# Hybrid attention and pooling block on eight cores: another order of the first weight units and of their loads

**Profiler page.** How to read it: one execution, slowest core, us unless ns; L and a number is a source line. 1 busy time by engine, 2 the same in 40 slices (tenths; PEclk the granted TensorE clock), 3 DMA queues, 4 the chain that set the end, 5 groups by cost and what they waited for, 6 DMA issues and landing times.

```text
span 342.8 us, 5616 instructions; the slowest of 8 cores (338.4 to 342.8 us)
## 1 busy us (share of the span) xinstructions
PE 328.2 (96%) x2225; PEld 304.4 (89%) x2225; DVE 223.9 (65%) x315; ACT 184.8 (54%) x333; POOL 59.6 (17%) x59
## 2 busy tenths in 40 slices
PE   4999999999999999999999999999999999999990
PEld 2799998889999999999999999999988888888890
DVE  0897955499677658485785859876856545555511
ACT  2887665663653733826647476664544363345412
POOL 0000587300000040042084502000000020020300
PEclk9999999999999999999999999999999999999997
DMA  6999974008687195365253534747776755746055
GB/s 166 343 332 309 317 226 170 7 0 181 201 294 246 63 270 176 109 170 154 108 185 124 184 113 139 210 157 256 204 217 201 226 188 184 236 164 214 0 122 122
DMA packets 19770, 62.46 MB, mean 182 GB/s; under 512 B 2720, under 2 KB 3488, under 8 KB 19616
## 3 DMA queue, kind: packets, MB, share of 16 engines
q1 hardware_dynamic: 19312, 61.83, 58.0%
q10 hardware_dynamic: 432, 0.27, 0.5%
HBM read 60.00 MB, written 2.10 MB: 181 GB/s over the span
## 4 chain that ended last, share of the span: by engine, by line
PE 78%; DVE 6%; DMA 5%; issue 4%; POOL 3%; ACT 2%; ACTq 0%; POOLq 0%; DVEq 0%
PE ps L1063 23%; PE ps L1064 23%; PE ps L1065 23%; DMA raw<-in_weights 3%; DVE wl L765 2%; DMA xt<-in_x_t 2%; PE ps L1200 1%; PE ps L1211 1%; PE ps L1213 1%; POOL sq_sum L436 1%; PE ps L1199 1%; ACT wh L502 1%; PE ps L1110 1%; PE ps L1113 1%; PE ps L1116 1%
## 5 line engine op out<-in xcount | busy, mean ns | idle before, releaser
L765 DVE TENSOR_TENSOR wl<-raw,wh 128x1024 fp32r<-128x1024 f32 x72 | 93.6, 1304 | 56.2 <-ACT wh L502 56.0
L1063 PE MATMUL ps<-act_h,wl 128*128 128x256 f32 (+1 forms) x384 | 110.1, 287 | 0.0
L502 ACT ACTIVATE wh<-raw 128x1024 fp32r<-128x1024 f32 (+1 forms) x76 | 77.7, 1037 | 59.4 <-DMA raw<-in_weights 36.6
L1065 PE MATMUL ps<-act_l,wh 128*128 128x256 f32 (+1 forms) x384 | 109.2, 284 | 0.0
L1064 PE MATMUL ps<-act_h,wh 128*128 128x256 f32 (+1 forms) x384 | 109.1, 284 | 0.0
L1063 PEld LDWEIGHTS ps<-act_h,wl 128*128 128x128 f32 x384 | 73.2, 191 | 0.2
L1064 PEld LDWEIGHTS ps<-act_h,wh 128*128 128x128 f32 x384 | 73.3, 191 | 0.0
L1065 PEld LDWEIGHTS ps<-act_l,wh 128*128 128x128 f32 x384 | 73.2, 191 | 0.0
L1063 PE MATMUL ps<-wh,act_l 128*128 128x512 f32 (+1 forms) x104 | 35.6, 342 | 0.0
L1064 PE MATMUL ps<-wh,act_h 128*128 128x512 f32 (+1 forms) x104 | 35.4, 341 | 0.0
L1065 PE MATMUL ps<-wl,act_h 128*128 128x512 f32 (+1 forms) x104 | 35.4, 341 | 0.0
(11 more groups left out here) (151 smaller groups left out, 522.7 us busy)
## 6 DMA issues: line engine op xcount, KB each, us to landing
raw<-in_weights SPq DMA_DIRECT2D x88, 512.0 KB, 4.6
h<-in_weights SPq DMA_DIRECT2D x12, 512.0 KB, 11.2
h<-in_x_own SPq DMA_DIRECT2D x4, 512.0 KB, 7.0
out<-h SPq DMA_DIRECT2D x8, 256.0 KB, 4.3
xt<-in_x_t SPq DMA_DIRECT2D x6, 256.0 KB, 12.8
raw<-in_weights SPq DMA_DIRECT2D x4, 256.0 KB, 6.1
halo_t<-in_x_halo_t SPq DMA_DIRECT2D x4, 256.0 KB, 12.6
fg<-in_fgain SPq DMA_DIRECT2D x1, 1024.0 KB, 7.7
```

Of the source, the lines that this page charges most:

```text
L502: return nc.scalar.activation(dst, src, ACT.Copy, scale=scale)
L765: tt(split_slot(n, wl, xw_l), raw_buf(n), split_slot(n, wh, xw_h).bitcast(F32), ALU.subtract).then_inc(w_low, 1)
L1063: mm(out_ap, x_l, y_h, start=first, stop=False)
L1065: return mm(out_ap, x_h, y_l, start=False, stop=last)
```

**Old kernel.**

| | before |
|---|---|
| median of 3 runs | 343.66 us (343.54 to 343.93) |
| the profiled execution | 344.65 us |
| its span, slowest core (all cores) | 342.8 us (338.4 to 342.8) |
| TensorE busy | 328.2 us (96%) |
| TensorE weight loads busy | 304.4 us (89%) |
| VectorE busy | 223.9 us (65%) |
| ScalarE busy | 184.8 us (54%) |
| moved by DMA | 62.46 MB, mean 182 GB/s |

**Computes.**

```python
h_n = rms_norm(h, norm_gain)                 # h: meta tokens, then the 2048 frames, D_MODEL = 2048
proj = h_n @ w_in                            # [q 1024 | k 128 | v 128 | g_attn 1024 | u_pool 1024 | g_pool 1024]
a = swa_sink_attention(rope(q), rope(k), v, sinks)      # 16 heads of 64, two key and value heads, chunks of 64
p = multiscale_pool(u_pool, pool_w, pool_scale)         # trailing means over 2, 4, 8, 16 tokens, then products
h = h + concat([a * silu(g_attn), p * silu(g_pool)]) @ w_out
out = rms_norm(h, final_norm_gain)                      # meta tokens dropped, float32 throughout
```

**Change tried.** The list begins with one unit of q block 0 and one of q block 1 for the same input tiles 0 and 1. All loads of the first two units are issued on the SP queue, in the order in which they are used; the ACT queue issues the gain alone. TensorE and ScalarE go through input tile 0 for both units, then through input tile 1. The sums of q block 1 stand in banks 5 and 7, and the row of reciprocal roots goes through bank 6. The places of some of the work between units move by one or two units.

```diff
     for i in range(KV_UNITS):
         s += [("q", 0, 2 * i), ("q", 0, 2 * i + 1), ("kv", 0, i)]
-    s += [("q", 1, i) for i in range(Q_UNITS)]
+    s.insert(1, ("q", 1, 0))
+    s += [("q", 1, i) for i in range(1, Q_UNITS)]
...
-AT_Q1, AT_OUT = AT["q", 1, 0], AT["out", 0, 0]
+AT_Q1, AT_OUT = AT["q", 1, 1], AT["out", 0, 0]
+Q_BANKS = ((0, 1), (5, 7))
...
-SQUARES_AT = [6 + i for i in range(KT // 2)]
+SQUARES_AT = [7 + i for i in range(KT // 2)]
 RSTD_AT = AT_Q1 + 2
 RSTD_ROW_AT = AT_Q1 + 4
-K_AT = AT_Q1 + 11
-Q_AT = (AT_Q1 + 9, AT_Q1 + 14)
-SCORES_AT = (29, 36, 44, 53)
+K_AT = AT_Q1 + 10
+Q_AT = (AT_Q1 + 9, AT_Q1 + 15)
+SCORES_AT = (30, 36, 44, 53)
...
-            for n in range(FIRST):
-                for half in range(2):
-                    k, cols = 2 * n + half, ts(half, BANK)
-                    sp.dma_start(raw_buf(n)[:, cols], weights[n, :, cols]).then_inc(w_first[k], 16)
-                    if k >= FIRST_X_ACT:
-                        sp.dma_start(xt[:, k, :], x_t[n, :, half, :]).then_inc(x_first[k], 16)
+            for k in range(2):
+                sp.dma_start(xt[:, k, :], x_t[0, :, k, :]).then_inc(x_first[k], 16)
+                for n in range(FIRST):
+                    sp.dma_start(raw_buf(n)[:, ts(k, BANK)], weights[n, :, ts(k, BANK)]
+                                 ).then_inc(w_first[FIRST * k + n], 16)
...
-                    copy(q_tok[:, t, ts(g, BANK)], ps[:, t, :]).then_inc(q_evac, 1)
+                    copy(q_tok[:, t, ts(g, BANK)], ps[:, Q_BANKS[g][t], :]).then_inc(q_evac, 1)
...
             act.dma_start(gain_c[:], gain).then_inc(gain_in, 16)
-            for k in range(FIRST_X_ACT):
-                n, half = divmod(k, 2)
-                act.dma_start(xt[:, k, :], x_t[n, :, half, :]).then_inc(x_first[k], 16)
             act.wait_ge(zeroed, 1)
             nc.scalar.activation(fin[:, 0, 0:1], half_c[:, 0:1], ACT.Exp)
-            for n in range(FIRST):
-                split(n)
+            act.wait_ge(gain_in, 16)
+            for k in range(2):
+                input_high(k)
+                for n in range(FIRST):
+                    act.wait_ge(w_first[FIRST * k + n], 16)
+                    cols = ts(k, BANK)
+                    copy(wh[:, n, cols], raw_buf(n)[:, cols]).then_inc((half_high, w_high)[k], 1)
...
-            for k in range(2 * FIRST):
-                n, half = divmod(k, 2)
-                dve.wait_ge((half_high, w_high)[half], n + 1)
-                cols = ts(half, BANK)
-                tt(wl[:, n, cols], raw_buf(n)[:, cols], wh[:, n, cols].bitcast(F32), ALU.subtract
-                   ).then_inc((half_low, w_low)[half], 1)
+            for k in range(2):
                 input_low(k)
+                for n in range(FIRST):
+                    dve.wait_ge((half_high, w_high)[k], n + 1)
+                    cols = ts(k, BANK)
+                    tt(wl[:, n, cols], raw_buf(n)[:, cols], wh[:, n, cols].bitcast(F32), ALU.subtract
+                       ).then_inc((half_low, w_low)[k], 1)
...
+            def first_units():
+
+                for k in range(2):
+                    for n in range(FIRST):
+                        u_h, u_l = unit(n, BANK)
+                        outs = [(ps[:, bank, :], t) for t, bank in enumerate(Q_BANKS[n])]
+                        pe.wait_ge(x_hi, k + 1)
+                        pe.wait_ge((half_high, w_high)[k], n + 1)
+                        for o, t in outs:
+                            mm(o, own(act_h)(k, t), u_h[:, k, :], start=k == 0, stop=False)
+                        pe.wait_ge(x_lo, k + 1)
+                        for o, t in outs:
+                            mm(o, own(act_l)(k, t), u_h[:, k, :], start=False, stop=False)
+                        pe.wait_ge((half_low, w_low)[k], n + 1)
+                        for o, t in outs:
+                            last = mm(o, own(act_h)(k, t), u_l[:, k, :], start=False, stop=False)
+                        if k == 1:
+                            last.then_inc(unit_done, 1)
...
                 if i == 0 and m < 2:
-                    pe.wait_ge(q_evac, TILES + m + 1)
+                    pe.wait_ge(q_evac, m + 1)
```

More of the change, by code:

```diff
@@ L188 @@
 FIRST = 2
-FIRST_X_ACT = 2
 WARM_UP = 4
@@ L294, in build @@
             sem("gain_in"), sem("const_in"), sem("zeroed"), sem("ident_ready"), sem("h_in"))
-        x_first = [sem(f"x_first{k}") for k in range(2 * FIRST)]
+        x_first = [sem(f"x_first{k}") for k in range(2)]
         w_first = [sem(f"w_first{k}") for k in range(2 * FIRST)]
@@ L526, in input_high @@
             def input_high(k):
-                if k < 2 * FIRST:
+                if k < 2:
                     act.wait_ge(x_first[k], 16)
@@ L674, in _ @@
             act.dma_start(gain_c[:], gain).then_inc(gain_in, 16)
-            for k in range(FIRST_X_ACT):
-                n, half = divmod(k, 2)
-                act.dma_start(xt[:, k, :], x_t[n, :, half, :]).then_inc(x_first[k], 16)
             act.wait_ge(zeroed, 1)
             nc.scalar.activation(fin[:, 0, 0:1], half_c[:, 0:1], ACT.Exp)
-            for n in range(FIRST):
-                split(n)
+            act.wait_ge(gain_in, 16)
[5 more added lines that the diff above has]
+                    copy(wh[:, n, cols], raw_buf(n)[:, cols]).then_inc((half_high, w_high)[k], 1)
             for n in range(UNITS):
-                if n == AT_Q1 + Q_UNITS:
+                if n == AT["q", 1, Q_UNITS - 1] + 1:
                     queries(1)
@@ L700, in _ @@
                     act.wait_ge(rstd_tp, 1)
-                    copy(rstd_row[:], ps[:, 5, U0:COLS]).then_inc(rstd_ev, 1)
+                    copy(rstd_row[:], ps[:, 6, P + U0:P + COLS]).then_inc(rstd_ev, 1)
                 if n == RSTD_AT + 2:
@@ L965, in _ @@
             dve.wait_ge(gain_in, 16)
-            for k in range(2 * FIRST):
-                n, half = divmod(k, 2)
-                dve.wait_ge((half_high, w_high)[half], n + 1)
-                cols = ts(half, BANK)
-                tt(wl[:, n, cols], raw_buf(n)[:, cols], wh[:, n, cols].bitcast(F32), ALU.subtract
-                   ).then_inc((half_low, w_low)[half], 1)
-                input_low(k)
+            for k in range(2):
+                input_low(k)
+                for n in range(FIRST):
[3 more added lines that the diff above has]
+                       ).then_inc((half_low, w_low)[k], 1)
             for n in range(UNITS):
@@ L1167, in queries @@
                     pe.wait_ge(kv_evac, 1 + TILES)
-                    pe.wait_ge(rstd_ev, 1)
+                    pe.wait_ge(q_evac, 2 * TILES)
                 else:
@@ L1180, in keys @@
                 pe.wait_ge(ident_ready, 1)
+                pe.wait_ge(rstd_ev, 1)
+                pe.wait_ge(q_evac, 2 * TILES)
                 for v in range(KVH):
@@ L1243, in between @@
                     for t in range(1 + TILES):
-                        last = tp(ps[:, 5, ts(t, P)], rstd_b[:, t, :], ident[:])
+                        last = tp(ps[:, 6, ts(1 + t, P)], rstd_b[:, t, :], ident[:])
                     last.then_inc(rstd_tp, 1)
@@ L1272, in _ @@
                 mm(ps[:, 7, 0:2 * P], s_a[:, 0:P], s_a[:, 0:2 * P], start=True, stop=True)
-            for n in range(FIRST):
-                first_unit(n)
-                between(n)
+            first_units()
             for n, (kind, a, i) in enumerate(SEQUENCE[:OUT_END[OUTS - 2] + 1]):
@@ L1282, in _ @@
                         pe.wait_ge(x_lo, 2 * i + 2)
-                    token_unit(n, i, BANK, (0, 1), own(act_h), own(act_l),
-                               lambda t: pe.wait_ge(q_evac, t + 1) if a == 1 else None)
+                    token_unit(n, i, BANK, Q_BANKS[a], own(act_h), own(act_l), lambda t: None)
                 elif kind == "kv":
```

**Effect.** Slower: a run takes 0.86% more time than it did.

| | before | after |
|---|---|---|
| time | 343.68 us (343.54 to 343.93, 4 runs) | 346.29 and 347.03 us |
| ratio to before | 1 | 1.0086, 95% interval 1.0062 to 1.0110 |
| profiled execution | 344.65 us | 346.29 us |
| span of the slowest core | 342.8 us | 344.2 us |

Runs in which some cores showed a mean granted clock of 0.91 or under (two more of the changed kernel, of 361.9 and 362.0 us) are left out of the times and ratios of every kernel here. The change costs 0.9%, about 3.0 us, where 1.4 us of gain were forecast.

A forecast was written before the change was run, and what follows sets the result against it. TensorE was taken to bound the kernel. 343.66 us minus 1.5 (earlier start) minus 0.6 (query wait) would be 341.6 us; half was taken back for a gap before the third unit and its clock, giving 342.3 us, range 341.2 to 344.0 us.

The forecast's parts named there:

- The first matmul near 5 us: Start of the kernel: with tile 0 first on the SP queue, TensorE's first real matmul comes nearly 4 us earlier.
- Some 1.5 us remain at the third unit: Third unit: its weights land at 12.9 us, it starts near 15.2 us, keeping at best 1.5 of 4 us.
- A gap before the third unit and its clock: Ahead of the third unit: idle time and lower clock, for which half was taken back from 341.6 us, giving 342.3 us.
- The way to the slower side: First units done by 12 us, 3 us idle, half clock about 5 us: costs 2.6 us, gives 344.2 us; slower 0.17.
- Moving the transposes takes away the 0.6 us wait: Transposes of the queries: standing one or two units further on, they should lose TensorE's 0.6 us wait for the low part.
- All other work keeps its size: Rest of the kernel: work outside the start and the query wait keeps its size, adding nothing to the sum.

**Why the prediction was wrong.**

The prediction was 342.3 us with 341.2 to 344.0 us as its range, and measured was a ratio of 1.0086, about 346.6 us. It added up two gains: 1.5 us from an earlier start of TensorE and 0.6 us from a wait for the rotated queries that was to vanish, less 0.7 us for a gap ahead of the third weight unit.

**The main cause.** The changed kernel has two losses, which fall on different cores, and its time is that of the slowest of eight. One is a wait of TensorE of up to 2.5 us for the low part of the rotated queries, made by moving the transposes that need it from unit 26 to unit 28 of the list. The other is an idle time of up to 3.3 us between the second and the third unit, behind which four of the eight cores ran the third unit at a granted clock near 0.50. Repairing one leaves the other to set the end: with the transposes put back alone the ratio was 1.0055, with the idle time filled with matmuls of zeros alone it was 1.0061, and with both it was 0.999 (343.53 and 343.65 us in two runs, against a median of 343.97 us before). So the single repairs won about 1.1 and 0.9 us, and both together about 3.3 us. That last number is what shows that the two together are the whole loss; it rests on two runs.

**"The first matmul near 5 us", 4 us earlier than before: right.** It came at 4.93 us on core 2, at 4.7 to 6.7 us over the cores. The tile was first in its queue and TensorE began 0.40 us after its warm-up. On core 2 it even began at full speed, 0.71 us for a pair of matmuls where it had been 1.19 us; on cores 0 and 6, which began as early, the pair took 1.19 us as before.

**"Some 1.5 us remain at the third unit": right for the core that was read, wrong as a term of the sum.** The forecast was that the third unit would start at 15.2 us, and on core 2 it was 15.18 us. (256 KB fewer were loaded ahead of its weights, as was argued, but because 256 KB of the halo moved behind them: the four input tiles are loaded ahead of them in both kernels.) All of it was read from one core, though. Further on, at the transposes of the keys (at unit 23, with the same work ahead of them in both kernels), the latest core came at 87.9 us before and at 87.8 us after. The term that was put at 1.5 us measured 0.1 us there; in two other kernels, one with each start, the latest core came at 87.2 us with the old one and at 88.8 us with the new one. These are single executions, but none shows a gain. Core 2 had won 1.1 us by this point and core 4 had lost 3.0 us. From 7 to 10 us one core of each pair of neighbours moved only 200 to 224 GB/s while the other had 341 to 384 GB/s; in three of four pairs the third unit began 1.3 to 2.1 us later on the core with less, and on four cores the gap cost clock on top. With the transposes put back and the new start kept, the mean span of the eight cores was 341.0 us, as before the change, and the slowest core's 344.1 us against 342.2 us: the new start won nothing on the mean core and set the cores apart.

The Trainium skill, HBM Reference, section Specifications (TRN2), says that the two cores of a domain share its bandwidth and that each gets about 358 GB/s when both stream. The even split does not hold in this stretch, in which the pairs moved 541 to 607 GB/s in sum but 134 to 161 GB/s apart; the measurement decides.

**"A gap before the third unit and its clock": seen, and too small.** The way to the slower side was named: idle for some 3 us, then half clock for about 5 us, ending at 344.2 us. It happened on cores 0, 4, 6 and 7, with some 3 us of half clock on core 4 (0.50 from 16 to 18 us, 0.53 from 18 to 19 us, 1.00 after). Five matmuls of zeros in the gap held all eight cores at 1.00 from 16 to 19 us. Core 0, whose share of the bandwidth was as small in both kernels (224 and 191 GB/s from 7 to 10 us), came to the transposes of the keys 1.6 us earlier with them. The end came later than that 344.2 us because the 0.6 us that was to be won at the queries became a loss.

The Trainium skill, TensorE: Matmul & The Clock Gate, section "Part 1: The HAM clock gate", says that the array's clock drops to 1.2 GHz when it has been idle and comes back with sustained work. The trace agrees: 0.50 granted after 3.27 us idle on core 4. With the transposes alone put back, core 1 stayed at 1.00 after a gap of 3.5 us, so the length of a gap did not decide it alone.

**"Moving the transposes takes away the 0.6 us wait": the step that failed.** It was argued that one or two units more of time make the wait shorter. But VectorE's low part for these transposes is tied to the same place in the list and moved with them, from behind the split of unit 28 to behind that of unit 30, so the slack between the two did not grow. On core 2 unit 30's weights landed 8.86 us after their issue, and the wait became 2.5 us (2.1 us on core 3, 1.4 us on core 1, at most 0.4 us elsewhere). They were issued 2.7 us behind a load of 512 KB of the residual input; that this load made them late is argued, no run moved it. With the transposes put back the wait was at most 0.9 us on any core. The wait had a second cost that the sum did not have at all: behind its 2.1 us, core 3 ran at a granted clock near 0.50 for some 4 us (0.56, 0.50, 0.50 and 0.73 in the slices from 103 to 107 us), worth 1.7 us more. In the kernel before, the move alone, with nothing of the new start, cost 0.3% (1.0030, interval 1.0014 to 1.0046). That run's profile shows no such wait on any core, so its microsecond is seen in the time and argued to the landing.

**"All other work keeps its size": right.** TensorE was busy for 328.2 us before and 326.6 us after on core 2. The new banks and the order of blocks cost nothing that can be measured, since the kernel with both losses repaired contains them and runs at the time of before.

**What stays open.** Why one core of each pair goes first in the new kernel is not known. It was so in all 20 pairs of the five profiled kernels that have all first loads on one queue (114 to 226 GB/s apart), and in none of the eight pairs of the two with the old order (1 to 94 GB/s). With the first two tiles back on the second queue the pairs were still 78 to 151 GB/s apart, so the number of queues does not explain it, and the new order of transfers was not tried without the new order of units. How much of the start's loss would be left with even pairs is open too.

**What to carry to other kernels.**

Read a term of a sum on all cores and at a point with the same work ahead of it: an early start that is worth 1.1 us on the core you look at can be worth nothing on the one that ends last. When a consumer is moved later to give its producer time, check that the producer's place does not move with it, and which load its engine's order now puts ahead of it. Price a wait of TensorE with the clock that may fall behind it. Two losses on different cores do not add up, and repairing one shows only a part of its worth; run both repairs together before you judge either.

**What the hardware showed that was not expected.**

- The two cores of a pair can be fed very unevenly for microseconds: 223 and 384 GB/s on cores 4 and 5 from 7 to 10 us, in a kernel in which both run the same program. Which of the two goes first changes from one profiled kernel to the next.
- TensorE's granted clock fell to 0.50 behind gaps of 2.4 to 3.3 us on four cores, and in the middle of the kernel behind 2.1 us on core 3 (1.6 us on core 3 of the kernel with the filled gap). It stayed at 1.00 behind 2.3 and 2.5 us on core 2, and once behind 3.5 us.
- The speed of the first real matmuls did not follow from the idle time behind the warm-up. In the changed kernel a pair took 0.71 us behind 0.40 us idle (core 2) and 0.70 us behind 1.35 to 1.57 us (cores 3, 5 and 7), but 1.19 us on cores 0 and 6 with no idle time listed, and 1.19 us behind 1.79 us (core 1).
- The profile's granted clock reads 1.00 at the very start of a trace even where the matmuls came at half speed: in the kernel before, core 2 shows 1.00 from 7 to 10 us while a pair of 512 columns took 1.05 to 1.19 us. At a start the spacing of the matmuls is the safer reading.
